# Five packed score units a head in latent attention, and other jobs for the later modulation sums

**Profile.** How to read it: one execution, slowest core, us unless ns; L and a number is a source line. 1 busy time by engine, 2 the same in 40 slices (tenths; PEclk the granted TensorE clock), 3 DMA queues, 4 the chain that set the end, 5 groups by cost and what they waited for, 6 DMA issues and landing times. The chain is left out here.

```text
span 916.9 us, 13788 instructions; the slowest of 8 cores (908.4 to 916.9 us)
## 1 busy us (share of the span) xinstructions
PE 741.5 (81%) x4186; PEld 635.1 (69%) x4186; DVE 553.0 (60%) x872; ACT 403.9 (44%) x708; POOL 288.0 (31%) x166
## 2 busy tenths in 40 slices
PE   0468499999999997674697777999783998999992
PEld 0467378888887885474476565788762897999992
DVE  4954684776577464444499985777558254333336
ACT  2444143225225124333576654666543453555540
POOL 0524123014014015421396550000057594444420
PEclk9999799999999999787699988999996899999997
DMA  8944777468357376846998526242098345555501
GB/s 244 337 146 138 225 246 233 138 215 265 133 194 269 122 225 213 261 169 259 274 287 276 184 93 241 72 170 71 9 296 275 110 138 184 184 184 184 185 1 46
DMA packets 89367, 171.76 MB, mean 187 GB/s; under 512 B 4112, under 2 KB 55216, under 8 KB 86128
## 3 DMA queue, kind: packets, MB, share of 16 engines
q1 hardware_dynamic: 89296, 170.88, 57.5%
HBM read 129.71 MB, written 41.16 MB: 186 GB/s over the span
## 5 line engine op out<-in xcount | busy, mean ns | idle before, releaser
L1622 POOL TENSOR_TENSOR f_up_l<-f_up_raw,f_up_h 128x2048 fp32r<-128x2048 f32 x16 | 76.1, 4760 | 88.5 <-ACT f_up_h L1576 88.5
L1698 DVE TENSOR_TENSOR f_a_l<-f_act,f_a_h 128x256 fp32r<-128x256 f32 x32 | 30.0, 939 | 84.2 <-ACT f_a_h L1610 84.2
L105 PE MATMUL f_ps_u<-r_wk,f_up_h 128*128 128x256 f32 x256 | 73.4, 287 | 0.4 <-POOL f_up_l L1622 0.4
L106 PE MATMUL f_ps_u<-r_wk,f_up_l 128*128 128x256 f32 x256 | 73.3, 286 | 0.0
L107 PE MATMUL f_ps_u<-r_wk,f_up_h 128*128 128x256 f32 x256 | 73.3, 286 | 0.0
L1661 DVE TENSOR_TENSOR f_down_l<-r_down_raw,f_down_h 128x2048 fp32r<-128x2048 f32 x18 | 47.6, 2646 | 38.4 <-ACT f_down_h L1581 38.4
L105 PE MATMUL a_ps<-a_h_h,a_wk_h 128*128 128x512 f32 (+1 forms) x160 | 60.4, 377 | 7.3 <-POOL r_hq L709 5.1
L709 POOL TENSOR_TENSOR r_hq<-a_h_f,a_h_h 128x512 fp32r<-128x512 f32 (+1 forms) x32 | 36.3, 1145 | 79.4 <-ACT a_h_h L606 79.4
L106 PE MATMUL a_ps<-a_h_h,a_wk_l 128*128 128x512 f32 (+1 forms) x160 | 60.1, 376 | 0.0
L107 PE MATMUL a_ps<-r_hq,a_wk_h 128*128 128x512 f32 (+1 forms) x160 | 60.1, 375 | 0.0
L105 PE MATMUL a_ps<-k_wv_h,a_h_h 128*128 128x512 f32 (+1 forms) x144 | 57.4, 398 | 2.5 <-POOL k_wv_l L705 2.5
(11 more groups left out here) (281 smaller groups left out, 2244.4 us busy)
## 6 DMA issues: line engine op xcount, KB each, us to landing
a_raw<-ada_later SPq DMA_DIRECT2D x32, 512.0 KB, 4.6
k_scratch<-k_keys SPq DMA_DIRECT2D x32, 512.0 KB, 3.9
v_scratch<-k_vals SPq DMA_DIRECT2D x32, 512.0 KB, 4.4
l_vpair<-v_scratch SPq DMA_DIRECT2D x8, 2048.0 KB, 9.5
f_up_raw<-w_up SPq DMA_DIRECT2D x16, 1024.0 KB, 5.5
r_down_raw<-w_down SPq DMA_DIRECT2D x16, 1024.0 KB, 5.2
a_x<-x SPq DMA_DIRECT2D x16, 512.0 KB, 8.1
b_ada<-ada_first SPq DMA_DIRECT2D x8, 1024.0 KB, 14.9
```

The costliest lines, as they stand in the source:

```text
L105: pe.matmul(out, wh, xh, start=first, stop=False)
L106: pe.matmul(out, wl, xh, start=False, stop=False)
L1622: nc.gpsimd.tensor_tensor(up_l[:, i % SLOTS, :, :], up_raw[:, i % SLOTS, :, :], up_h[:, i % SLOTS, :, :].bitcast(F32), ALU.subtract).then_ ...
L1698: nc.vector.tensor_tensor(a_l[:, f % 3, :], act2[:, f % 2, :], a_h[:, f % 3, :].bitcast(F32), ALU.subtract).then_inc(al_made, 1)
```

**Old kernel.**

| what | number |
|---|---|
| span of the slowest core | 916.9 us |
| TensorE busy | 741.5 us (81%) |
| VectorE busy | 553.0 us (60%) |
| ScalarE busy | 403.9 us (44%) |
| GpSimd busy | 288.0 us (31%) |
| a later modulation sum (line 800) | 32 of 1,278 ns |
| its weights, issue to landing | 4.6 us median, 512 KB each |
| first and last score product of latent attention | start at 551.7 and 645.5 us |

**Task.**

```python
mod = c_act @ w_ada[l] + b_ada[l]
shift1, scale1, gate1, shift2, scale2, gate2 = [m[:, None, :] for m in jnp.split(mod, N_MOD, axis=-1)]
h = x * (1.0 + scale1) + shift1
...
scores = (jnp.einsum('bqhd,bkhd->bhqk', qn_blk, kn_pre)
          + jnp.einsum('bqhr,bkr->bhqk', qr_blk, kr_pre)).astype(jnp.float32) * (MLA_QK_DIM ** -0.5)
...
allowed = k_chunk[None, :] <= q_chunk[:, None]
scores = jnp.where(allowed, scores, jnp.finfo(jnp.float32).min)
p = jax.nn.softmax(scores, axis=-1)
return jnp.einsum('bhqk,bkhd->bqhd', p.astype(v_pre.dtype), v_pre)
```

**Modification.** The key stage: the 32 sums get a new schedule. Before, eight belonged to each group: one a job over the four key jobs and the four value jobs, two a key job in the last group. Now the first group has four, one behind each of its value jobs; the second and third have ten each, one behind each key job and value job and three behind the last value job; the last has eight, two a key job. In a value job the sum comes behind the normalisation of x instead of ahead of it.

Latent attention: the late tile's first three units (A0 to A2) are one block of 1536 keys with one minimum and one exponential; the early tile's first unit is B; the early tile's second unit and the late tile's fourth, each needed by half of its rows, are packed in one unit X. Queries carry the factor and the sign, so a minimum takes the maximum's place. The high and low parts lie side by side, so that one product takes both. GpSimd makes the totals, the diagonals of reciprocals and the last two steps of the output.

The core of the diff; the lines that it takes out of latent attention are in the listing above.

```diff
+        def modulations(g, j):
+
+            if g == NG - 1:
+                return 2 if SBK <= j < SBV else 0
+            if g == 0:
+                return 1 if SBV <= j < LATE else 0
+            return 3 if j == LATE - 1 else 1 if SBK <= j < LATE else 0
+
+        def modulated(g, j):
+
+            return sum(modulations(a, b) for a in range(g + 1) for b in range(JOBS) if (a, b) < (g, j))
...
+                ahead = FIRST + SLOTS
                 last = g == NG - 1
                 for k in range(4):
                     store_keys(g, SBK + k)
-                    for n in range(2 * k, 2 * k + 2) if last else (k,):
+                    for n in range(modulated(g, SBK + k), modulated(g, SBK + k + 1)):
                         piece(ahead + n)
...
                     store_values(g, SBV + k)
-                    piece(ahead + (KD if last else 4) + k)
+                    for n in range(modulated(g, SBV + k), modulated(g, SBV + k + 1)):
+                        piece(ahead + n)
+                    if last:
+                        piece(ahead + ADA + k)
...
+                scale = 1.0 if j < OLAT else -MLA_SCALE
...
+                    nc.scalar.activation(to[other, half, 0:OWN], ps[rows, j % BANKS, 0:OWN], ACT.Copy, scale=scale)
+                    out = nc.scalar.activation(to[rows, half, 0:OWN], ps[rows, j % BANKS, 0:OWN], ACT.Copy, scale=scale)
...
+            def modulate(n):
+
+                m, k = divmod(n, KD)
+                n += FIRST
                 dve.wait_ge(raw_loaded[n % SLOTS], 16 * (n // SLOTS + 1))
                 weights = raw[:, n % SLOTS, :]
-                nc.vector.scalar_tensor_tensor(out=weights, in0=weights, scalar=1.0, in1=A["c_row"][:, :], op0=ALU.mult, op1=ALU.mult, accum_out=R["mod"][:, 2 + g, k:k + 1]).then_inc(ada_used, 1)
+                nc.vector.scalar_tensor_tensor(out=weights, in0=weights, scalar=1.0, in1=A["c_row"][:, :], op0=ALU.mult, op1=ALU.mult, accum_out=R["mod"][:, 2 + m, k:k + 1]).then_inc(ada_used, 1)
...
-                    for k in (j - SBK,) if g < NG - 1 else range(2 * (j - SBK), 2 * (j - SBK) + 2):
-                        modulate(g, k)
+                    for n in range(modulated(g, j), modulated(g, j + 1)):
+                        modulate(n)
                     t = j - SBK
...
-                    if g < NG - 1:
-                        modulate(g, 4 + j - SBV)
                     if SBV < j < SBV + 3:
                         for t in (2 * (j - SBV) - 2, 2 * (j - SBV) - 1):
                             if t < tiles:
                                 nc.vector.tensor_scalar(x[:, t, :], x[:, t, :], moments[:, t, 0:1], rstd[:, t:t + 1], ALU.subtract, ALU.mult).then_inc(xhat_made, 1)
+                    for n in range(modulated(g, j), modulated(g, j + 1)):
+                        modulate(n)
...
+            def high(h, u):
+                n = h * UNITS + u
+                act.wait_ge(turned, h * TURNS + u + 1)
+                at_least(act, pv_done, n - SPLIT_RING + 1)
+                nc.scalar.activation(split[:, n % SPLIT_RING, :, 0, :], ps_t[:, u % 2, :, :], ACT.Copy).then_inc(high_made, 1)
+
...
+            def exponential(h, to, scores, column, bias_made, done):
+                act.wait_ge(bias_made, h + 1)
+                at_least(act, turned, (h - 2) * TURNS + X + 1)
+                at_least(act, total_made, h - 1)
+                nc.scalar.activation(to, scores, ACT.Exp, bias=least[:, h % 2, column:column + 1], scale=-1.0, accum_out=sums[:, h % 2, column:column + 1]).then_inc(done, 1)
+
+            for k in range(HEADS + 2):
+                if made(k - 2):
+                    act.wait_ge(pv_done, (k - 1) * UNITS)
+                    at_least(act, y_sum_made, k - 2)
+                    nc.scalar.activation(y_low[:, :, :, :], ps_y[HD:P, :, :, :], ACT.Copy).then_inc(y_low_made, 1)
+                if made(k - 1):
+                    high(k - 1, A0)
+                    high(k - 1, A1)
+                    high(k - 1, A2)
+                if made(k):
+                    exponential(k, w_a[:, k % 2, :], ps_s[:, 0:3, :].rearrange("p a b -> p (a b)"), 0, a_bias, a_exp)
+                if made(k - 1):
+                    high(k - 1, B)
+                if made(k):
+                    exponential(k, w_x[:, k % 2, :], ps_s[:, X, :], 1, x_bias, x_exp)
+                if made(k - 1):
+                    high(k - 1, X)
+                if made(k):
+                    exponential(k, w_b[:, k % 2, :], ps_s[:, B, :], 2, b_bias, b_exp)
+                if made(k - 1):
+                    act.wait_ge(turned, (k - 1) * TURNS + INV + 1)
+                    at_least(act, y_made, k - 2)
+                    nc.scalar.activation(shares[rows_of(k - 1), :, :], ps_t[0:HD, INV % 2, 0:2, :], ACT.Copy).then_inc(shares_made, 1)
...
+            for k in range(1, HEADS + 2):
+                if made(k - 1):
+                    h = k - 1
+                    pool.wait_ge(a_exp, h + 1)
+                    pool.wait_ge(x_exp, h + 1)
+                    pool.wait_ge(b_exp, h + 1)
+                    at_least(pool, inverse_made, h)
+                    at_least(pool, diagonal_made, h)
+                    nc.gpsimd.tensor_scalar(total[:, 0:1], sums[:, h % 2, 1:2], half[:, 0:1], sums[:, h % 2, 0:1], ALU.mult, ALU.add)
+                    nc.gpsimd.tensor_scalar(total[:, 1:2], sums[:, h % 2, 1:2], half[:, 1:2], sums[:, h % 2, 2:3], ALU.mult, ALU.add).then_inc(total_made, 1)
...
+                    h = k - 2
+                    rows = rows_of(h)
+                    pool.wait_ge(total_made, min(k, HEADS))
+                    pool.wait_ge(y_sum_made, h + 1)
+                    nc.gpsimd.tensor_tensor(y_all[rows, :, :], y_sum[rows, :, 0, :], y_sum[rows, :, 1, :], ALU.add).then_inc(y_all_made, 1)
+                    pool.wait_ge(y_all_made, h + 1)
+                    pool.wait_ge(shares_made, h + 1)
+                    to = R["y"][rows, 4 + h // 2, :].rearrange("p (a b) -> p a b", a=2)
+                    nc.gpsimd.tensor_tensor(to, y_all[rows, :, :], shares[rows, :, :], ALU.mult).then_inc(y_made, 1)
+                if made(k - 1):
...
+                    pool.wait_ge(inverse_made, k)
+                    at_least(pool, turned, (k - 2) * TURNS + INV + 1 if k > 1 else 0)
+                    for tile in range(2):
+                        out = nc.gpsimd.tensor_scalar(diagonal[:, tile, :], R["ident"][:, :], inverse[:, 1 - tile:2 - tile], None, ALU.mult)
+                    out.then_inc(diagonal_made, 1)
...
+            def low(h, u):
+                n = h * UNITS + u
+                dve.wait_ge(high_made, n + 1)
+                nc.vector.tensor_tensor(split[:, n % SPLIT_RING, :, 1, :], ps_t[:, u % 2, :, :], split[:, n % SPLIT_RING, :, 0, :].bitcast(F32), ALU.subtract).then_inc(low_made, 1)
+
+            def minimum(h, column, scores, scores_done, done):
+                dve.wait_ge(scores_done, h + 1)
+                nc.vector.tensor_reduce(least[:, h % 2, column:column + 1], scores, AX.X, ALU.min).then_inc(done, 1)
+
...
+            for k in range(HEADS + 2):
+                if made(k - 2):
+                    low(k - 2, X)
+                if made(k):
+                    minimum(k, 0, ps_s[:, 0:3, :].rearrange("p a b -> p (a b)"), a_done, a_least)
+                if made(k - 2):
+                    dve.wait_ge(y_low_made, k - 1)
+                    at_least(dve, y_all_made, k - 3)
+                    nc.vector.tensor_tensor(y_sum[rows_of(k - 2), :, :, :], ps_y[0:HD, :, :, :], y_low[:, :, :, :], ALU.add).then_inc(y_sum_made, 1)
+                if made(k - 1):
+                    low(k - 1, A0)
+                    low(k - 1, A1)
+                if made(k):
+                    mine = least[:, k % 2, :]
+                    minimum(k, 1, ps_s[:, X, :], x_done, x_least)
+                    dve.wait_ge(a_least, k + 1)
+                    dve.wait_ge(x_least, k + 1)
+                    nc.vector.tensor_tensor(mine[0:HALF, 0:1], mine[0:HALF, 0:1], mine[0:HALF, 1:2], ALU.min).then_inc(a_bias, 1)
+                if made(k - 1):
+                    low(k - 1, A2)
+                if made(k):
+                    minimum(k, 2, ps_s[:, B, :], b_done, b_least)
+                    dve.wait_ge(b_least, k + 1)
+                    nc.vector.tensor_tensor(mine[HALF:P, 2:3], mine[HALF:P, 2:3], mine[HALF:P, 1:2], ALU.min).then_inc(b_bias, 1)
+                    dve.wait_ge(a_bias, k + 1)
+                    nc.vector.tensor_copy(mine[0:HALF, 1:2], mine[0:HALF, 0:1])
+                    dve.wait_ge(b_bias, k + 1)
+                    nc.vector.tensor_copy(mine[HALF:P, 1:2], mine[HALF:P, 2:3]).then_inc(x_bias, 1)
+                if made(k - 1):
+                    dve.wait_ge(total_made, k)
+                    at_least(dve, diagonal_made, k - 1)
+                    nc.vector.reciprocal(inverse[:, :], total[:, :]).then_inc(inverse_made, 1)
+                    low(k - 1, B)
...
+            def product(out, h, at, width, j, flags):
```

(200 more changed lines are left out.)

11 lines of the change are left out of this document (4 added, 7 removed).

**Effect.** New time over old: 1.0079, so slower.

The changed kernel is slower: its runs stand at 1.0079 times those of the kernel before (95% interval 1.0041 to 1.0118), about 7 us more, where 908 us, 18 us less, had been forecast. The two traces lie further apart than the runs do: the spans of cores 0 to 3 average 927.2 us after and 913.5 before, and the profiled execution of the kernel before, at 918.36 us, was shorter than the median of its runs. So the lines say where the time went; how much it was is read from the ratios.

The account below looks back on a forecast made before the run. The prediction took TensorE as the key stage's limit from the second token group on. From 926 us it took 4 (key stage), 13 (latent attention) and a microsecond or two (start), giving 908 us, range 897 to 918.

Parts of the forecast that it names:

- 4 in the key stage: Key stage: 13 us and 1 us for the clock taken off, 5 us added twice, for -4 us.
- 13 in latent attention: Latent attention, 109 us before: 11 us a head instead of 13, with fill and drain some 4 us longer, about -13 us.
- the rest for the start: Start of the kernel: a microsecond or two less, added to the sum to reach 908 us.
- The price of the three sums: Key stage, behind the last value job of groups two and three: TensorE waits for the third sum, 5 us added twice.
- The first group's gain: Key stage, first group: sums moved behind the first value job take off 13 us, and 1 us for the clock.
- the gap there is one wait: Key stage, first stretch: VectorE's 13.8 us wait for the first later-modulation sum's weights makes TensorE lose 13.4 us.
- 10.5 forecast: Latent attention: fewer transposes and value products bring TensorE from 11.6 to about 10.5 us a head.
- 8 forecast: Latent attention: three reductions for one six-bank round of maxima bring VectorE from 9.8 to about 8 us a head.
- The 13 us a head before: Latent attention, its middle before the change: each head was taken to last 13 us.
- not 11: Latent attention after the change: five packed units for six were counted to take 11 us a head.
- 4 us more: Latent attention, fill and drain: some 4 us longer than before the change.
- The way in which it could end slower: Latent order costs 14 us a head and triple sums stall 7 us twice: 933 us; chance of slower 0.07.

**Why the prediction was wrong.**

It forecast 18 us less (4 in the key stage, 13 in latent attention, the rest for the start) and the change took about 7 us more (ratio 1.0079, interval 1.0041 to 1.0118).

**The main cause of the slower time is the three modulation sums in a row behind the last value job of the second and third group.** The whole change with the same ten sums a group, but never three together, ran at 0.9989 of the kernel before (0.9956 to 1.0022): 8.3 us below the whole change, and level with before. VectorE takes its work in order, so the first slice of the next group stayed unread until the third sum was done, 7.3 us behind the value job where one sum takes 1.2 us. The Trainium skill says the same of this engine (TensorE: Matmul & The Clock Gate, "Architectural detail: the array is 16× 32×32, not 1× 128×128": VectorE and ScalarE are strict FIFO), and the trace agrees: the read of that slice starts at 209.68 us, when the third sum ends.

**The price of the three sums was nearly right.** The prediction added 5 us of waiting twice: the weights come through two slots, so the third piece is issued only after the first sum. On core 3 TensorE waited 6.1 and 5.7 us there; in the same two places it had waited 1.8 and 0.4 us before. The term left out the clock: after each of the two waits the granted clock stood at 0.50 for some 4 us, which cost 1.6 us more each time.

**The first group's gain, 13 us of wait and 1 us for the clock, did not come.** The step that failed is "the gap there is one wait": the prediction put TensorE's stall of 13.4 us in the first group down to VectorE's wait for the weights of its first sum alone, and credited all of it to moving the sums. But that wait (11.4 us on core 3) ran beside a second of nearly the same length: ScalarE stood 9.2 us in front of the third key job for a buffer whose store the transfer queue had not issued, because two modulation pieces stood ahead of it in the queue, waiting for slots. With the sums moved, the same key job waited 9.9 us, VectorE stood 14.05 us for it, and TensorE's stall fell from 13.3 to 9.8 us only. With the sums broken up and the key stores put ahead of those pieces, the stall fell to 4.0 us, from the 9.2 with the sums broken up alone, and the key stage of the profiled run ended 6.7 us earlier. The longer wait was credited in full, though the trace of before had both.

**The latent stage gave 3.4 us on core 3 where 13 were forecast.** The work shrank as forecast: TensorE's busy time fell from 11.5 to 10.2 us a head (10.5 forecast) and VectorE's from 9.8 to 7.7 (8 forecast). Two terms of the sum were mis-sized. The 13 us a head before were a misreading: heads followed each other every 12.5 us, and the 25 reductions that the prediction's rows count in 52 us, six a head, say the same. And a head afterwards took 11.9 us, not 11, because the sum had no term for GpSimd's diagonals: VectorE made the reciprocal behind its last minimum, GpSimd then took 597 ns for each of two diagonals, and TensorE waited 1.6 us a head for them; with its 10.2 us of work that makes 11.8. What lies outside seven head periods grew only from 22.6 us (110.1 - 7 x 12.5) to 23.4 (106.7 - 7 x 11.9), where 4 us more had been allowed. In the kernel with the new latent attention alone, moving the reciprocal ahead cut the wait to 0.9 us a head, now for the split of unit B, the head to 11.3 us and the stage by 4.8 us. The latent attention alone ran at 0.9961 (0.9931 to 0.9992), some 3.6 us faster, so it did not cause the loss; the sums alone ran at 1.0130, 12 us slower.

**The sum itself was a little off.** Eight heads at 2 us less and 4 us of fill and drain make -12, not -13; 926 - 4 - 13 is 909; and no row stands behind the microsecond or two for the start. The first product of the projections started 0.4 us earlier than before (mean of cores 0 to 3, 34.9 and 34.5 us).

**The way in which it could end slower was put in the wrong place.** It asked for a latent head of 14 us on top of stalls of 7 us twice; instead stalls of some 6 us and their clock were enough, because the gain set against them in the first group was not there.

**What to carry to other kernels.**

Before a wait is credited to a change, look through the same stretch on every engine for a second wait that ends at about the same time: only about the difference between the two is to be had (11.4 against 9.2 us here, and the stall fell by 3.5). Work that is off the critical path must not be bunched in front of what the critical engine reads next, above all when its inputs come through two slots: the same ten sums a group cost 8.3 us more with three together than spread over the jobs. Before a length is multiplied by a count, check it against a second row: 25 reductions at six a head are more than four heads in 52 us. A store that frees a buffer should not stand in a queue behind a load that waits for a slot.

**What of the hardware had not been expected.**

A stall can cost more than its length. The windows of the changed kernel on core 3 around the first of the two long waits (length, busy time of PE, PEld, DVE, ACT, POOL, granted clock, DMA share, GB/s):

```profile
202.00:206.00 4.00, 2.55 (x14) 1.76 (x12) 1.68 (x3) 1.78 (x3) 0.00 (x0) 1.00 0.91 296
206.00:210.00 4.00, 0.00 (x0) 0.00 (x0) 2.70 (x5) 0.00 (x0) 0.00 (x0) 0.72 0.62 210
210.00:214.00 4.00, 3.36 (x10) 2.79 (x11) 3.92 (x6) 0.63 (x1) 1.28 (x1) 0.50 0.80 245
214.00:218.00 4.00, 4.00 (x21) 3.13 (x19) 2.29 (x5) 2.94 (x5) 1.57 (x2) 0.93 0.50 200
```

TensorE stood idle for 6.1 us, the granted clock fell to 0.50 (1.2 of 2.4 GHz), and the first transposes and products afterwards took 3.4 us (210.64 to 214.08) where the same set ahead of the stall took 1.8 (200.73 to 202.56): 1.6 us on top of each long wait. Shorter waits are not free of it. With the sums broken up, TensorE waited 2.0 us on core 3 behind the last value job of the second group and the clock stayed at 1.00 (until 210 us, behind another wait of 1.9 us); behind that of the third group it waited 2.1 us, and the clock fell all the same:

```profile
278.00:280.00 2.00, 1.09 (x5) 1.12 (x6) 1.95 (x5) 0.63 (x1) 0.31 (x1) 0.72 0.87 283
280.00:282.00 2.00, 2.00 (x6) 1.52 (x6) 1.97 (x4) 0.00 (x0) 0.96 (x1) 0.50 0.83 271
```

The same set took 3.4 us there too (278.91 to 282.33). So what a wait of 2 us cost differed by 1.6 us from place to place.

A diagonal of 128x128, one input and a scalar for each partition, took 597 ns on GpSimd and 284 ns on VectorE in the kernel before. The Trainium skill (GPSIMD Engine Reference, "4.1 Engine selection") calls one-input operations on GpSimd roughly line-rate; at this size the measurement differs, 2.1 times as long, and it decides.
